# All four feed-forward products as seven block products, on one Trainium2 core

## The edit

- `conv_ffn_up` makes its product in seven block products too: a step takes gate block g and value block g + 22 as the two output halves, 4 k blocks per product, 22 steps. T1, T2 and T4 and the value rows lie in x's memory, T3 overwrites B12 in h. SyncE loads 2 x 512 KB per step. GpSimd makes the four weight sums of the next step ahead of the multiply. C11 is copied to u by ScalarE, the other three quarters are summed into u by VectorE; the centred terms are made from u; taps, SiLU and multiply follow one step behind. Loops are written out.
- Since x's memory is overwritten, `channel_rms` stores x to DRAM (8 DMAs of 512 KB), and `block_product` loads it back block by block, on ScalarE's queue.
- Block 1's down product becomes `block_product` too, in three parts (4, 4 and 3), 12 steps. P1 and P6 keep to banks 0 and 1 in every step. The modulation terms: 48 loads of 512 KB through a ring of four, and 128 multiply-adds [128 x 512] on VectorE with the condition as the scalar (4 after the first x update of a step, 8 at its end), then 16 row sums on TensorE (a matmul with a single column of ones), four ScalarE copies and four turns. Both conditions are now worked out only in the four pieces that are used for both.
- Block 2's down product keeps its parts (6 and 5).
- `GATE_ORDER` is changed, and one constant.

```diff
-def channel_rms(nc, T, src, dst, kd, at, n, gain, shift=None):
+def channel_rms(nc, T, src, dst, kd, at, n, gain, shift=None, store=None):
...
+            @block.sync
+            def _(sp):
+                if store is not None:
+                    for k in range(kd):
+                        sp.dma_start(store[k], src[:, k, :]).then_inc(src_stored, 16)
+                    sp.wait_ge(src_stored, 16 * kd)
...
-def block_product(nc, T, w, rhs, x, gate):
+def block_product(nc, T, w, rhs, x, gate, bounds, store, terms=None):
...
+    spans = list(zip(bounds[:-1], bounds[1:]))
+    widest = max(b - a for a, b in spans)
...
+    both = [i for i in range(PIECES) if i * HALF < 2 * D]
+    rows_of_terms = [(i, v) for i in range(PIECES) for v in range(2 if i in both else 1)]
+    loads = [(i, c) for i in range(PIECES) for c in range(KD // 2)]
+    added_after = {unit: at + 1 for at, unit in enumerate(adds)}
+    last_add = lambda i, k: added_after[(i, k, 1 if i in both else 0)]
+    per_step = -(-len(adds) // (len(steps) - 1))
+    summed = [0]
+    for i in range(1, len(steps)):
+        ready = sum(last_add(p, KD - 1) <= per_step * (i - 1) + 4 for p, _ in rows_of_terms)
+        summed.append(min(ready, 4 * (summed[-1] // 4 + 1)))
...
+            BANK_1, BANK_6, TERM_BANK, TURN_BANK = 0, 1, 2, 3
+            bank_c = lambda i: 4 + 2 * (i % 2)
+            bank_d = lambda i: 5 + 2 * (i % 2)
...
+                def ask(upto):
+                    nonlocal asked
+                    while asked < min(upto, len(loads)):
+                        i, c = loads[asked]
+                        if asked >= RING:
+                            j, d = loads[asked - RING]
+                            sp.wait_ge(term_added, last_add(j, 2 * d + 1))
+                        sp.dma_start(ring[:, asked % RING, :, :],
+                                     w_mod.rearrange("(k p) n -> p k n", p=P)[:, 2 * c:2 * c + 2, i * HALF:(i + 1) * HALF]
+                                     ).then_inc(mod[asked % RING], 16)
+                        asked += 1
...
+                    if terms is not None and i >= 1:
+                        ask(RING + sum(last_add(j, 2 * d + 1) <= per_step * (i - 2) + 4 for j, d in loads))
...
+                def sum_rows(done, upto):
+                    for r in range(done, upto):
+                        i, v = rows_of_terms[r]
+                        if r == 0:
+                            pe.wait_ge(one_made, 2)
+                        if r % 4 == 0 and r >= 4:
+                            pe.wait_ge(rows_kept, r // 4)
+                        pe.wait_ge(term_added, last_add(i, KD - 1))
+                        g = r % 4
+                        nc.tensor.matmul(T.ps[TERM_BANK][32 * g:32 * g + 32, :], one[:, :], acc[:, r % 4, :], start=True, stop=True
+                                         ).then_inc(row_made, 1)
+                def turn(t):
+                    pe.wait_ge(rows_kept, t + 1)
+                    for q in range(4):
+                        last = nc.tensor.matmul(T.ps[TURN_BANK][:, 16 * t + 4 * q:16 * t + 4 * q + 4], rows[:, q * P:(q + 1) * P], quarters,
+                                                start=True, stop=True)
...
+                    bc, bd = bank_c(i), bank_d(i)
                     pe.wait_ge(weights[i % 2], 64 * (i // 2 + 1))
-                    if i >= 2:
-                        pe.wait_ge(c11_added, i - 1)
-                    product(ba, a11(i), b11(part)).then_inc(p1_made, 1)
+                    if i >= 1:
+                        pe.wait_ge(c11_added, i)
+                    product(BANK_1, a11(i), b11(part)).then_inc(p1_made, 1)
                     if n == 0:
                         pe.wait_ge(acts_made, 4 * part + 4)
                     pe.wait_ge(sums_made, 4 * i + 4)
-                    if i >= 2:
-                        pe.wait_ge(u2_made, i - 1)
-                    product(bb, s2(i), t2(part)).then_inc(p6_made, 1)
+                    if i >= 1:
+                        pe.wait_ge(u2_made, i)
+                    product(BANK_6, s2(i), t2(part)).then_inc(p6_made, 1)
                     pe.wait_ge(p1_kept, i + 1)
-                    product(ba, a12(i), b21(part), False).then_inc(c11_made, 1)
+                    product(BANK_1, a12(i), b21(part), False).then_inc(c11_made, 1)
...
+                    if terms is not None and i >= 1:
+                        if turns < summed[i - 1] // 4:
+                            turn(turns)
+                            turns += 1
+                        sum_rows(summed[i - 1], summed[i])
                     pe.wait_ge(u3_made, i + 1)
...
+                order = [b for n in range(pairs) for b in (n, n + pairs)]
+                for b in order:
+                    act.dma_start(x[:, b, :], store[b]).then_inc(x_loaded[b], 16)
...
+                def add_terms(upto):
+                    nonlocal at
+                    while at < min(upto, len(adds)):
+                        i, k, v = adds[at]
+                        piece = i * (KD // 2) + k // 2
+                        dve.wait_ge(mod[piece % RING], 16 * (piece // RING + 1))
+                        r = rows_of_terms.index((i, v))
+                        part, row = acc[:, r % 4, :], ring[:, piece % RING, k % 2, :]
+                        col = cond[:, v * KD + k:v * KD + k + 1]
+                        if k == 0:
+                            if r >= 4:
+                                dve.wait_ge(row_made, r - 3)
+                            nc.vector.tensor_scalar(part, row, col, None, ALU.mult).then_inc(term_added, 1)
+                        else:
+                            dve.wait_ge(term_added, added_after[(i, k - 1, v)])
+                            nc.vector.scalar_tensor_tensor(out=part, in0=row, scalar=col, in1=part, op0=ALU.mult, op1=ALU.add
+                                                           ).then_inc(term_added, 1)
+                        at += 1
...
+                    turn = part + 1 < len(spans) and n == pairs - 1
...
+                    if part == 0:
+                        dve.wait_ge(x_loaded[n], 16)
+                        dve.wait_ge(x_loaded[n + pairs], 16)
                     dve.wait_ge(c11_made, i + 1)
                     add_to(n, EARLY, ba, c11_added)
+                    if terms is not None and i >= 1:
+                        add_terms(per_step * (i - 1) + 4)
...
+                    if terms is not None and i >= 1:
+                        add_terms(per_step * i)
+                if terms is not None:
+                    add_terms(len(adds))
+                    dve.wait_ge(turned, 4)
...
+def conv_ffn_up(nc, T, w_up, conv_w, conv_b, h, out, lead, x):
+    room = x[:, :, :].rearrange("p k n -> p (k n)")
+    t1, t2, t4 = (room[:, i * KH * HALF:(i + 1) * KH * HALF].rearrange("p (k n) -> p k n", k=KH) for i in range(3))
+    val = room[:, 3 * KH * HALF:4 * KH * HALF].rearrange("p (s n) -> p s n", s=2)
+    b11, b12, b21, b22 = h[:, 0:KH, EARLY], h[:, 0:KH, LATE], h[:, KH:KD, EARLY], h[:, KH:KD, LATE]
+    t3 = b12
...
+                def product(bank, lhs, rhs, first=True):
+                    for k in range(KH):
+                        last = nc.tensor.matmul(T.ps[bank][:, :], lhs[:, k, :], rhs[:, k, :], start=(first and k == 0), stop=(k == KH - 1),
+                                                skip_group_check=not first)
+                    return last
+                for g in range(KF):
+                    ba, bb, bc, bd = (4 * (g % 2) + i for i in range(4))
+                    pe.wait_ge(weights[g % 2], 32 * (g // 2 + 1))
+                    if g >= 2:
+                        pe.wait_ge(c11_kept, g - 1)
+                    product(ba, a11(g), b11).then_inc(p1_made, 1)
+                    if g == 0:
+                        pe.wait_ge(acts_made, 4)
+                    pe.wait_ge(sums_made, 4 * g + 4)
+                    if g >= 2:
+                        pe.wait_ge(u2_made, g - 1)
+                    product(bb, s2(g), t2).then_inc(p6_made, 1)
+                    pe.wait_ge(p1_kept, g + 1)
+                    product(ba, a12(g), b21, False).then_inc(c11_made, 1)
...
+                    pe.wait_ge(u3_made, g + 1)
+                    product(bc, a22(g), t4, False).then_inc(c21_made, 1)
+                    pe.wait_ge(c22_kept, g + 1)
+                    product(bd, s4(g), b22, False).then_inc(c12_made, 1)
...
+                weight_sums(0)
+                for g in range(KF + 1):
+                    if g + 1 < KF:
+                        weight_sums(g + 1)
+                    if g >= 1:
+                        pool.wait_ge(silu_made, g)
+                        pool.wait_ge(tap_b, 2 * g)
+                        nc.gpsimd.tensor_tensor(out[:, g - 1, :], out[:, g - 1, :], val[:, (g - 1) % 2, :], ALU.mult).then_inc(out_made, 1)
...
+                for g in range(KF + 1):
+                    if g >= 1:
+                        f = g - 1
+                        act.wait_ge(c11_kept, f + 1)
```

(72 more changed lines are left out.)

305 lines of the change are left out of this document (135 added, 170 removed).

## The computation

```python
def conv_ffn(h, w_up, conv_w, conv_b, w_down):     # w_up (1024, 5632), w_down (2816, 1024)
    u = depthwise_conv(h @ w_up, conv_w) + conv_b   # width 3 along the tokens
    gate, val = jnp.split(u, 2, axis=-1)
    return (jax.nn.silu(gate) * val) @ w_down

def ada_terms(cvec, w_mod, b_mod):                  # w_mod (1024, 6144), for c and for the context's c
    m = jax.nn.silu(cvec) @ w_mod + b_mod
```

## The kernel as it stood

| | us |
|---|---|
| median of 3 runs | 5772.0 (5768.3 to 5777.33) |
| the profiled execution's own time | 5767.4 |
| its span (first to last instruction) | 5765.7 |
| TensorE busy | 4935.8 (86%) |
| VectorE busy | 1748.0 (30%) |
| ScalarE busy | 1313.8 (23%) |
| GpSimd busy | 608.5 (11%) |
| mean granted TensorE clock | 0.922 of full speed |

### One profiled run, no edit

How to read it: one execution, slowest core, us unless ns; L and a number is a source line. 1 busy time by engine, 2 the same in 40 slices (tenths; PEclk the granted TensorE clock), 3 DMA queues, 4 the chain that set the end, 5 groups by cost and what they waited for, 6 DMA issues and landing times. The chain is left out here.

```text
span 5765.7 us, 68405 instructions
## 1 busy us (share of the span) xinstructions
PE 4935.8 (86%) x27225; PEld 2643.7 (46%) x27225; DVE 1748.0 (30%) x3126; ACT 1313.8 (23%) x2082; POOL 608.5 (11%) x475
## 2 busy tenths in 40 slices
PE   6688888897989778999989768777888886999898
PEld 2254654542544533444434325566646642444344
DVE  5433243203620611111100035544515611111222
ACT  2222122102420620222200112323313411222200
POOL 0020120100010010000000022122300001000121
PEclk9898888898999889999999979888999998999999
DMA  3501101111021121111133111110010001111111
GB/s 76 81 19 29 36 7 34 34 30 26 1 71 51 34 84 33 37 40 36 33 107 95 61 34 44 43 44 16 29 41 1 1 27 29 40 36 40 40 31 60
DMA packets 302359, 232.26 MB, mean 40 GB/s; under 512 B 31155, under 2 KB 267366, under 8 KB 302054
## 3 DMA queue, kind: packets, MB, share of 16 engines
q1 hardware_dynamic: 302090, 228.40, 14.1%
HBM read 203.69 MB, written 24.67 MB: 40 GB/s over the span
## 5 line engine op out<-in xcount | busy, mean ns | idle before, releaser
L779 PE MATMUL psum<-ffn_in,up_slots 128*128 128x512 f32 x2816 | 1212.9, 594 | 54.3 <-DMA up_slots<-in_w_up_dram 35.7
L779 PEld LDWEIGHTS psum<-ffn_in,up_slots 128*128 128x128 f32 x2816 | 537.0, 191 | 730.3 <-issue 730.3
L816 DVE SCALAR_TENSOR_TENSOR conv<-u,conv_cols_a,conv 128x1024 f32<-128x1024 f32 x88 | 113.0, 1284 | 983.4 <-ACT conv L798 983.4
L2403 PE MATMUL psum<-hidden,w_slots 128*128 128x512 f32 x704 | 306.2, 597 | 9.6 <-DMA w_slots<-in_ffn_w_down_dram 9.6
L795 ACT ACTIVATE u<-psum 128x512 f32<-128x512 f32 x176 | 105.1, 597 | 892.8 <-PE psum L779 892.8
L2929 PE MATMUL psum<-h,w_slots 128*128 128x512 f32 (+1 forms) x576 | 218.6, 540 | 38.7 <-issue 36.5
L830 POOL TENSOR_TENSOR hidden<-conv 128x1024 f32 x44 | 103.1, 2344 | 1317.4 <-DVE conv L820 1317.4
L2403 PEld LDWEIGHTS psum<-hidden,w_slots 128*128 128x128 f32 x704 | 134.1, 191 | 176.4 <-issue 166.5
L1687 PE MATMUL psum<-x,w_slots 128*128 128x512 f32 x384 | 175.0, 619 | 34.5 <-issue 24.2
L2929 PEld LDWEIGHTS psum<-h,w_slots 128*128 128x128 f32 x576 | 112.5, 197 | 142.2 <-issue 137.3
L1687 PEld LDWEIGHTS psum<-x,w_slots 128*128 128x128 f32 x384 | 76.3, 200 | 133.2 <-issue 133.2
...
## 6 DMA issues: line engine op xcount, KB each, us to landing
...
w_slots<-in_ffn_w_down_dram SPq DMA_DIRECT2D x8, 1408.0 KB, 12.4
...
```

What stands on the lines that cost most here:

```text
L779: last = nc.tensor.matmul(T.ps[b][:, :], slots[:, q, k, :], h[:, k, j * HALF:(j + 1) * HALF], start=(k == 0), stop=(k == KD - 1))
L816: nc.vector.scalar_tensor_tensor(out=conv[:, q, :], in0=u[:, q, first:first + S], scalar=conv_w[first][:, bass.ds(col, 1)], in1=conv[:, q, :],
L2403: last = nc.tensor.matmul(T.ps[bank][:, :], slots[:, b % 2, k, :], rhs[:, k, j * HALF:(j + 1) * HALF], start=(k == 0), stop=(k == KF - 1))
```

## On the chip

Run time went down by 2.9%.

The changed kernel takes 5600.58 us (median of 4 runs, 5599.95 to 5606.95) where the kernel before, on the same chip, took 5771.59 (4 runs, 5768.3 to 5777.33): a ratio of 0.9705, 95% interval 0.9688 to 0.9722, 171 us less. The range given, 5588 to 5668, holds it; the single number, 5622, is 21 too high, and the measured time is within 2 us of rival B's 5602.

What follows compares the result with a forecast made beforehand. TensorE at its upper clock level was taken to bound all four stages. Up stages -132.2, first down -16.4, second down +2.0, rest +0.3 sum to -146.3 us from 5767.4: 5621.1, stated as 5622, range 5588 to 5668.

Steps and rivals of the forecast that it cites:

- rival B: First down stage: VectorE's adds fit, GpSimd's sums falling into VectorE's waits; stalls 7.9 us, total 5602 us; chance 0.22.
- -132.2: Both up stages, in us: -151.0 for fewer matmuls, +13.2 for starts, +7.0 for ends, -1.4 for semaphores.
- rival C: Up steps lose cover through ScalarE's order or exclusion; one microsecond per step gives 5666 us, half gives 5644; chance 0.24.
- +3.5: End of each up stage: last update, centred term, four taps and multiply take 10.2 us instead of 6.7.
- the 1.5 for a clock that falls in the wait: Start of each up stage: 1.5 us more because TensorE's clock falls while it waits, part of 6.6 us.
- Stalls 24.4: First down stage: TensorE waits 24.4 us for VectorE, 11.4 in three 3 k steps, 4.9 and 8.1 at changes of part.
- the 3.0 of clock: First down stage: two long stalls each cost 1.5 us more through TensorE's clock, +3.0 us (0 to 9).
- 0.90 in the other eight: First down stage: each VectorE add takes 0.90 us in eight pieces, against 0.70 in the pieces with two conditions.
- 3.0 behind GpSimd: First down stage, 3 k steps: VectorE's first eight adds lose 3.0 us to GpSimd's sums, ending at 11.0.
- +1 (0 to 4): Second down stage: x's loads delay first weights up to 5 us, mostly hidden behind activation sums; +1 us, bounds 0 to 4.
- beside 3.15 MB of weights at some 300 GB/s: Second down stage: x's 8 DMAs of 512 KB share the transfer with these weights; first weights up to 5 us later.
- +4.9: End of first down stage: last adds, row, copy, turn and small sums cost 4.9 us more than before.

Runs made afterwards that it cites:

- e7: Changed kernel with x requested after the first step's weights, P6 waiting only for T2 and S2, last additions between the last step's updates: 5573.56 us.
- e3: Changed kernel with each of VectorE's 128 additions for the modulation terms covering one column instead of 512: 5598.26 us, first down stage 305.6.
- e2: Changed kernel with ScalarE waiting for the first step's weights before it issues the loads of x, in both down stages: 5590.52 us.
- e6: Changed kernel with a second, unread multiply-add ahead of each of the 128 additions of modulation terms: 5666.55 us, first down stage 378.0.
- e8: Changed kernel with x stored in DRAM in pieces of 128 columns, so that its packets are of 512 bytes: 5597.0 us.

## Afterwards

### Why the prediction was right, and where it was wrong

**Pace and counts: right.** 0.429 us per recorded matmul holds in all four stages. In the first down stage a 4 k step without a row sum takes 24.03 us (56 x 0.429 = 24.02).

**Up stages: right, 6.8 us too cautious.** -132.2 was forecast, -139.0 measured. No step waits (in the whole first up stage TensorE waits 20.2 us for its first weights, counted from the stage before, and 1.5 for GpSimd): rival C had no share in it. The end is 9.6 us (2835.5 to 2845.1) where 6.7 stood, +2.9 for a forecast of +3.5. The start is mis-sized: P6 came 1.1 us earlier than worked out, and the 1.5 for a clock that falls in the wait did not come: the wait was 1.46 us and not 4.32, and the granted clock in it and in P6 was 1.00. What is left for the start is -69.8 + 75.5 - 2.9 + 0.7 = 3.5 for 6.6. e7 shows 1.6 more of it to be had.

**First down stage: the forecast's own mechanism failed.** "Stalls 24.4" and the 3.0 of clock were 27.4 of its terms; the waits show 2.0, e3 agrees (2.5 ahead of the last step), and the granted clock is 1.00 from 2892 to 3110. Without these terms the forecast is 304.2 us, and with x's loads out of the way the stage takes 302.1 (e2). Timeline of one 3 k step of the changed kernel, for which u3 was forecast at 16.0 to 16.7:

```profile
3094.85 2.74 PE L580 MATMUL psum<-hidden,down_slots 128*128 128x512 f32 x6
3095.65 0.48 DVE L691 TENSOR_SCALAR term_sums<-mod_ring,cond_columns 128x512 f32<-128x512 f32 x1
3096.23 6.98 DVE L694 SCALAR_TENSOR_TENSOR term_sums<-mod_ring,cond_columns,term_sums 128x512 f32<-128x512 f32 x7
3100.24 1.02 POOL L568 TENSOR_TENSOR down_sums<-down_slots 128x384 f32<-128x384 f32 x1 [16.64 <-DMA down_slots<-in_ffn_w_down_dram]
...
3103.13 0.67 DVE L715 TENSOR_TENSOR partial<-partial,psum 128x512 f32<-128x512 f32 x1
3104.33 0.98 DVE L691 TENSOR_SCALAR term_sums<-mod_ring,cond_columns 128x512 f32<-128x512 f32 x1
3105.42 2.46 DVE L694 SCALAR_TENSOR_TENSOR term_sums<-mod_ring,cond_columns,term_sums 128x512 f32<-128x512 f32 x3
3107.80 0.68 DVE L727 TENSOR_TENSOR partial<-partial,psum 128x512 f32<-128x512 f32 x1
3107.81 1.05 PE L593 MATMUL psum<-term_sums,first_column 128*32 128x512 f32 x2
3108.79 1.55 PE L580 MATMUL psum<-act_sums,down_slots 128*128 128x512 f32 x3
```

u3 runs from 12.95 to 13.6. The working had three sizes wrong and a cover missing. (1) The additions: "0.90 in the other eight" pieces; here seven take 5.88 us where GpSimd is quiet (the last step), 0.84 each, and the first one of a row is a plain multiply of 0.48. (2) "3.0 behind GpSimd": the seven took 6.98, so 1.1. (3) u2 and the first update were given 1.4 and take 1.2. And the missing cover: P5 ends at 12.9, but the next thing in TensorE's order is not the product that waits for u3: a row sum stands between, and it covers u3's 0.68 us to within 0.1. The forecast counted the row sums as work and not as cover. The stage now stands on that edge: in e6, with more ahead of u3, TensorE waits for u3 in six steps, 24.2 us in all.

**Rival B was right in its number and half right in its mechanism.** It had GpSimd's sums out of the additions' way. They do overlap, and they do exclude each other, but a meeting is cheaper than the forecast had it. In the changed kernel it is mostly VectorE that pays: its 112 chained additions (L694) take 836 ns on average and 750 in the median, some 10 us in all, while GpSimd's sums of 512 columns stay at 1.27 to 1.32 us on average, and not the "over 2 us" forecast. In the step above GpSimd's first sum took its usual 1.02 us in the middle of the additions, which stand 0.84 us apart and take 0.75. In e6, with no gap between the additions, it was GpSimd that stood. The Trainium skill (SBUF — State Buffer, Who interferes with whom) has whichever of the two starts first hold the pair of ports for the whole instruction. The 6.63 us in e6 agree with it where one VectorE instruction follows the other without a gap. The 3.0 us that the forecast had VectorE lose among the first additions of a 3 k step do not follow from the rule: it was 1.1.

**x's loads: wrong, 13 us.** "+1 (0 to 4)" for the second down stage is 4.4 by e2, just above its own bound; for the first stage no term stood in the sum at all, and it is 8.7. The condition that the forecast named for being wrong, first weights over 10 us after their request, came true. The failed step is "beside 3.15 MB of weights at some 300 GB/s", which shares the bytes evenly. The rows of the two queues under e8 show otherwise: q10's packets of up to 4 KB (1024 columns of x) and q1's of 512 bytes (128 columns of weights) pass in equal numbers. x was served first. Cover was counted wrong too: GpSimd's sums do stand behind the activation sums, but in e2 P6 waits for them 2.19 us in the first down stage and 4.25 in the second, where the delay is 10.0 and 10.6.

The Trainium skill (DMA: Bandwidth & Descriptors, Queues, rings and completion order) says that each engine takes turns between the queues, a whole packet at a time. The rows agree: 566 packets beside 567, and 1161 beside 1158; with equal packets the first product came 5.9 us earlier. In the Trainium skill a packet is typically some 9 to 17 descriptors; the profile counts about one packet per row, and how many of them make a turn no run here shows. By this rule with the profile's packet sizes x gets eight parts of nine (2.06 of 2.34 MB in those rows, 88%). The 4.2 MB of x then pass with some 0.5 MB of weights, and the other 0.5 MB follow; at the measured 337 GB/s that is 5.25 MB in 15.6 us, an estimate beside the measured 16.46.

**Smaller terms.** The stage that stores x stays at 31.5 with 134 GB/s in it: hidden, as forecast. The end of the first down stage costs 4.0 of waiting and a slow row sum, near the +4.9.

**Why the total was near.** By the stages -146.3 was forecast and -171.5 came. The 25.2 are -6.8 (up stages), -25.4 (stalls and clock), -4.1 (the rest of the first down stage: start, end and semaphores) and -1.7 (norms and columns), against +8.7 for x in the first down stage and +4.1 in the second, nearly all of it x. (In the final number 21 of them are left, since it was reckoned from an execution some 4 us below its median: the forecast names the 4.6 us between them but adds only 0.9; with all of it, it reads 5625.7.) Mistakes of opposite sign made the forecast look better than its steps: that the range held is in part luck. So is the nearness of rival B's 5602, which left out x's 12.8 us as well and had the up stages, the stalls and the rest too long by 18.5. The lower end of the range, 5588, is 2 us below what its own terms give (5602 - 12.2).
